# Expert stage of a mixture-of-experts layer: one overflow block moves from the conditional tail into the pipelined loop

**Trace summary.** One profiled execution on the slowest core, in us unless ns is written; L12 is line 12 of the kernel. 1 busy time (PEld: TensorE's weight loads), 2 busy tenths in 40 slices (PEclk: granted clock), 3 DMA queues, 4 the chain that ended last, 5 costly groups with the idle time before them and its releaser, 6 DMA issues. The chain is left out here.

```text
span 3391.9 us, 38077 instructions
## 1 busy us (share of the span) xinstructions
PE 2937.9 (87%) x14651; PEld 2444.2 (72%) x14651; DVE 1618.3 (48%) x1581; ACT 1167.7 (34%) x1304; POOL 795.8 (23%) x679
## 2 busy tenths in 40 slices
PE   6997889999989977999699778888799379999992
PEld 3775658888878755888678777788477368888882
DVE  2888332222232433000208755555341369888985
ACT  4110331111112223121225333333320267778773
POOL 4220142222200004221112155556521210000002
PEclk8998889999999988999899999999799589999996
DMA  3100164222133412321221211110240199999994
GB/s 107 51 18 13 37 247 173 74 74 71 53 124 130 150 31 75 99 93 61 91 78 60 75 53 32 43 43 25 97 127 27 56 355 418 410 414 414 413 418 182
DMA packets 250613, 467.42 MB, mean 138 GB/s; under 512 B 15785, under 2 KB 178945, under 8 KB 225169
## 3 DMA queue, kind: packets, MB, share of 16 engines
q1 hardware_dynamic: 220897, 356.72, 29.4%
q0 software_dynamic: 21264, 78.45, 5.8%
q10 hardware_dynamic: 8352, 30.94, 2.3%
HBM read 374.53 MB, written 91.52 MB: 137 GB/s over the span
## 5 line engine op out<-in xcount | busy, mean ns | idle before, releaser
L2514 DVE TENSOR_TENSOR ex_w_lo<-xT,ex_w_hi 128x2048 fp32r<-128x2048 f32 x132 | 302.1, 2290 | 69.5 <-ACT ex_w_hi L2454 65.3
L2454 ACT ACTIVATE ex_w_hi<-xT 128x2048 fp32r<-128x2048 f32 x132 | 252.5, 1915 | 103.1 <-PE ps L104 56.7
L102 PE MATMUL ps<-hT_hi,ff_w_hi 128*128 128x512 f32 x704 | 277.9, 395 | 10.8 <-POOL hT_lo L322 10.7
L104 PE MATMUL ps<-hT_hi,ff_w_lo 128*128 128x512 f32 x704 | 276.5, 393 | 0.0
L103 PE MATMUL ps<-hT_lo,ff_w_hi 128*128 128x512 f32 x704 | 276.3, 392 | 0.0
L102 PE MATMUL ps<-ex_w_hi,ex_X_hi 128*128 128x512 f32 x528 | 212.1, 402 | 16.0 <-DVE ex_X_lo L2519 16.0
L104 PE MATMUL ps<-ex_w_hi,ex_X_lo 128*128 128x512 f32 x528 | 208.5, 395 | 0.0
L103 PE MATMUL ps<-ex_w_lo,ex_X_hi 128*128 128x512 f32 x528 | 208.1, 394 | 0.0
L97 POOL TENSOR_TENSOR ff_w_lo<-ff_w,ff_w_hi 128x1024 fp32r<-128x1024 f32 x44 | 105.2, 2392 | 335.1 <-ACT ff_w_hi L92 335.1
L444 DVE SCALAR_TENSOR_TENSOR y<-mx_u,par,y 128x1024 f32 x120 | 175.5, 1462 | 17.4 <-DVE y L444 1.2
L102 PE MATMUL ps<-hT_hi,ga_w_hi 128*128 128x512 f32 x448 | 176.7, 394 | 2.9 <-POOL hT_lo L322 2.9
(11 more groups left out here) (445 smaller groups left out, 7277.2 us busy)
## 6 DMA issues: line engine op xcount, KB each, us to landing
xT<-in_w_up_dram SPq DMA_DIRECT2D x66, 1024.0 KB, 9.4
ex_raw<-in_w_gate_dram SPq DMA_DIRECT2D x62, 1024.0 KB, 9.1
xT<-in_w_down_dram SPq DMA_DIRECT2D x62, 1024.0 KB, 9.8
scr_y<-ff_zero POOLq DMA_DIRECT2D x1, 24576.0 KB, 75.9
dn_w<-in_w_down_dram SPq DMA_DIRECT2D x44, 512.0 KB, 3.5
scr_y<-ex_yo POOLq DMA_DIRECT2D x33, 512.0 KB, 8.6
ga_w<-in_w_in_dram SPq DMA_DIRECT2D x28, 512.0 KB, 4.0
ff_w<-in_w_gate_dram SPq DMA_DIRECT2D x22, 512.0 KB, 3.9
```

The costliest lines, as they stand in the source:

```text
L102: pe.matmul(out, w_hi, x_hi, start=start, stop=False)
L104: return pe.matmul(out, w_lo, x_hi, start=False, stop=stop)
L2454: act.activation(w.hi[:, n % PART, :], raw[n % RAW], ACT.Copy).then_inc(rounded, 1)
L2514: dve.tensor_tensor(w.lo[:, n % PART, :], raw[n % RAW], w.hi[:, n % PART, :], ALU.subtract).then_inc(split, 1)
```

**Timings so far.**

| what | before |
|---|---|
| median of three runs | 3389.46 us (3388.74 to 3389.48) |
| profiled execution: own time, span | 3393.63 us, 3391.9 us |
| TensorE busy, whole span | 2937.9 us (87%) |
| TensorE busy from 3000 to 3200 us | 200.00 of 200.00 us, granted clock 1.00 |
| DMA share and rate from 3000 to 3200 us | 1.01, 414 GB/s |
| TensorE busy from 3306.3 to 3347.2 us | 25.90 of 40.90 us, granted clock 0.85 |
| DMA share and rate from 3306.3 to 3347.2 us | 0.16, 64 GB/s |
| median of a weight piece, from issue to landing | 9.1 (gate), 9.4 (up), 9.8 us (down) |
| stores of a block's output, `scr_y<-ex_yo` | 33 |

**Reference program.**

```python
def hierarchical_moe(h, rg_w, rg_b, re_w, re_b, w_gate, w_up, w_down):
    ...
    expert_ids = grp[:, None] * EXPERTS_PER_GROUP + top_i
    A = T * TOP_K_FINE
    ...
    counts = jnp.bincount(e_flat, length=N_EXPERTS)
    padded = ((counts + MOE_BLOCK - 1) // MOE_BLOCK) * MOE_BLOCK
    ...
    def expert_block(args):
        xb, e = args
        a = xb @ w_gate[e].astype(xb.dtype)
        u = xb @ w_up[e].astype(xb.dtype)
        return (jax.nn.silu(a) * u) @ w_down[e].astype(xb.dtype)

    y_buf = lax.map(expert_block, (x_buf, blk_expert)).reshape(P, d)
    y_s = (y_buf[dest].astype(jnp.float32) * w_s[:, None]).astype(h.dtype)
    out = jnp.zeros((T, d), h.dtype).at[tok_s].add(y_s)
```

**Modification.** A constant `ALWAYS = N_EXPERT + 1` takes the place of `N_EXPERT` in the loops of all engines, so that 33 blocks run in the pipeline. The 33rd is the first further block; it is computed whatever `count` is. Its expert is read by SyncE between the loads of the last fixed blocks, and its weights are loaded through that register by `load_of`, which is the old loop of `further` moved into a function. The conditionals begin with the second further block (`nested(1)`).

```diff
@@ -2258,10 +2258,12 @@
 
 
 
+
     PIECE = 4 * FE
     RAW, PART = 6, 4
     GATE, UP, DOWN = range(3)
-    N_STATIC = 6 * N_EXPERT
+    ALWAYS = N_EXPERT + 1
+    N_STATIC = 6 * ALWAYS
     with ExitStack() as ctx:
         loaded = semaphores(nc, K, *[f"ex_w_in{r}" for r in range(RAW)])
         rounded, split, used = semaphores(nc, K, "ex_w_rounded", "ex_w_split", "ex_w_used")
@@ -2288,8 +2290,8 @@
 
         def nth(kind, b):
 
-            if b >= N_EXPERT:
-                return N_STATIC + 6 * (b - N_EXPERT) + 2 * kind
+            if b >= ALWAYS:
+                return N_STATIC + 6 * (b - ALWAYS) + 2 * kind
             if kind == DOWN:
                 return min(6 * b + 8, N_STATIC - 2)
             return max(6 * b - 2, 0) + 2 * kind
@@ -2306,7 +2308,7 @@
                     with eng.If(count > o):
                         block(N_EXPERT + o)
                         nested(o + 1)
-            nested(0)
+            nested(1)
 
         with nc.Block(no_gpsimd_drain=True) as block:
 
@@ -2319,23 +2321,30 @@
                             sync.wait_ge(split, n - RAW + 1)
                         sync.dma_start(raw[n % RAW], views[kind][:, e, c * PIECE:(c + 1) * PIECE]).then_inc(loaded[n % RAW], 16)
 
+                def load_of(e, kind, b):
+                    for c in range(2):
+                        n = nth(kind, b) + c
+                        sync.wait_ge(split, n - RAW + 1)
+                        sync.dma_start(raw[n % RAW].rearrange("p (a n) -> p a n", a=1),
+                                       views[kind][:, bass.ds(e, 1), c * PIECE:(c + 1) * PIECE]
+                                       ).then_inc(loaded[n % RAW], 16)
+
                 for b in range(N_EXPERT):
                     load(GATE, b, b)
                     load(UP, b, b)
                     if b:
                         load(DOWN, b - 1, b - 1)
+                e = sync.value_load(experts[0:1, 0:1], min_val=0, max_val=N_EXPERT - 1)
+                load_of(e, GATE, N_EXPERT)
+                load_of(e, UP, N_EXPERT)
                 load(DOWN, N_EXPERT - 1, N_EXPERT - 1)
+                load_of(e, DOWN, N_EXPERT)
 
                 def further(b):
                     o = b - N_EXPERT
                     e = sync.value_load(experts[0:1, o:o + 1], min_val=0, max_val=N_EXPERT - 1)
                     for kind in (GATE, UP, DOWN):
-                        for c in range(2):
-                            n = nth(kind, b) + c
-                            sync.wait_ge(split, n - RAW + 1)
-                            sync.dma_start(raw[n % RAW].rearrange("p (a n) -> p a n", a=1),
-                                           views[kind][:, bass.ds(e, 1), c * PIECE:(c + 1) * PIECE]
-                                           ).then_inc(loaded[n % RAW], 16)
+                        load_of(e, kind, b)
                 over(sync, further)
 
             @block.gpsimd
@@ -2355,15 +2364,15 @@
                     gp.wait_ge(sem[b % 2], 16 * (b // 2 + 1))
                 gather(0)
                 gather(1)
-                for b in range(N_EXPERT):
-                    if b + 2 <= N_EXPERT:
+                for b in range(ALWAYS):
+                    if b + 2 <= ALWAYS:
                         gather(b + 2)
                     if b:
                         store(b - 1)
-                store(N_EXPERT - 1)
-                landed(gathered, N_EXPERT)
-                landed(stored, N_EXPERT - 2)
-                landed(stored, N_EXPERT - 1)
+                store(ALWAYS - 1)
+                landed(gathered, ALWAYS)
+                landed(stored, ALWAYS - 2)
+                landed(stored, ALWAYS - 1)
 
                 def further(b):
                     if b + 1 < N_EXPERT + N_OVER:
@@ -2424,17 +2433,17 @@
                         last.then_inc(used, 1)
 
                 turn_x(0)
-                for b in range(N_EXPERT):
+                for b in range(ALWAYS):
                     hidden(GATE, b)
                     if b:
                         turn_a(b - 1)
                     hidden(UP, b)
-                    if b + 1 < N_EXPERT:
+                    if b + 1 < ALWAYS:
                         turn_x(b + 1)
                     if b:
                         down(b - 1)
-                turn_a(N_EXPERT - 1)
-                down(N_EXPERT - 1)
+                turn_a(ALWAYS - 1)
+                down(ALWAYS - 1)
 
                 def further(b):
                     turn_x(b)
@@ -2486,14 +2495,14 @@
                     if b:
                         a_part(b - 1)
                     round(n + 2, n + 3)
-                    if b + 1 < N_EXPERT:
+                    if b + 1 < ALWAYS:
                         x_part(b + 1)
                         if b:
                             round(n + 4, n + 5)
                     if b:
                         y_part(b - 1)
-                a_part(N_EXPERT - 1)
-                y_part(N_EXPERT - 1)
+                a_part(ALWAYS - 1)
+                y_part(ALWAYS - 1)
 
                 def further(b):
                     n = nth(GATE, b)
@@ -2532,18 +2541,18 @@
                 rest(0, 1)
                 x_part(0)
                 rest(2, 3)
-                for b in range(N_EXPERT):
+                for b in range(ALWAYS):
                     n = nth(GATE, b) + PART
                     rest(n, n + 1)
                     if b:
                         a_part(b - 1)
                     rest(n + 2, n + 3)
-                    if b + 1 < N_EXPERT:
+                    if b + 1 < ALWAYS:
                         x_part(b + 1)
                     gated(b)
-                    if b and b + 1 < N_EXPERT:
+                    if b and b + 1 < ALWAYS:
                         rest(n + 4, n + 5)
-                a_part(N_EXPERT - 1)
+                a_part(ALWAYS - 1)
 
                 def further(b):
                     n = nth(GATE, b)
```

**Effect.** About level: a run takes 0.33% less time than it did.

| what | before | after |
|---|---|---|
| median of seven runs | 3389.46 us (3388.67 to 3394.18) | 3379.34 us (3377.25 to 3381.77) |
| ratio, with 95% interval | | 0.9967 (0.9956 to 0.9979) |
| profiled execution: own time, span | 3393.63 us, 3391.9 us | 3379.34 us, 3377.2 us |

The kernel became faster by about 0.33%: the ratio is worth 11.2 us, its interval 7.1 to 14.9 us. The two medians differ by 10.1 us.

What follows compares the result with a forecast made beforehand. The prediction took TensorE to bound the loop of fixed blocks. It summed 3389.46 - 13.0 (overlap in the pipeline) + 0.8 (count read late) = 3377.2 us, between 3373.5 and 3381.

Steps and rivals of the forecast that it cites:

- A block costs 17.77 us in the pipeline: In the loop of fixed blocks, TensorE always busy: copies at 3235.07 and, three blocks later, 3288.39 give 17.77 us each.
- 13.0 us fall away because work in line becomes work in the pipeline: Behind the fixed blocks, the further block's 30.79 us in plain order becomes one 17.77 us turn; last copy 13.0 us sooner.
- All of it lies on the path to the end: At the stage's end, the whole 13.0 us counts, because the combine stage can only gather once the last store landed.
- 0.8 us are given back, as the count is read behind the last landing: Before the combine stage's first gather, GpSimd reads the count only after the last store lands: estimated 0.8 us given back.
- Reading the expert in the middle of SyncE's stream could hold the weights back: In SyncE's stream, late weights expose two 9.4 us landings, pipeline ending about 3396 us; given little chance (slower: 0.02).

**Why the prediction was right.**

**The main cause.** The further block had cost 30.79 us from output copy to output copy, because its steps ran one behind another, after the pipeline had ended. In the pipeline it costs one turn, 17.78 us, in which TensorE is busy all the time. From the first output copy of the stage to the last the changed kernel needs 13.02 us less for the same 33 blocks, and the runs became 11.2 us shorter (ratio 0.9967, interval 0.9956 to 0.9979). Two windows of one turn's length, TensorE busy first, granted clock third from the end; the kernel before in its further block, then the changed one in its pipeline:

```profile
3311.50:3329.27 17.77, 10.06 (x38) 8.02 (x38) 12.02 (x6) 12.23 (x9) 2.85 (x2) 0.71 0.15 60
```

```profile
3286.70:3304.47 17.77, 17.77 (x86) 14.89 (x85) 15.92 (x9) 14.19 (x12) 1.65 (x2) 1.00 1.02 420
```

**"A block costs 17.77 us in the pipeline": right.** A block in the pipeline adds one full turn: in the changed kernel it took 17.78, and its last two steps from copy to copy are as before (14.96 and 8.06 us against 14.96 and 8.07). In the kernel that computes a 34th block, which nobody needs, a full turn again took 17.78. In the turn of the second window above the DMA engines were full (share 1.02), and TensorE still did not wait.

**"13.0 us fall away because work in line becomes work in the pipeline": right, and most of it is accounted for.** TensorE's waits in the further block make 10.0 us (7.7 for the low part of the rows, 0.9 for the gated product, 1.4 for the low part of the activations). The 7.7 show what plain order means; VectorE, kernel before:

```profile
3314.29 4.50 DVE L2514 TENSOR_TENSOR ex_w_lo<-xT,ex_w_hi 128x2048 fp32r<-128x2048 f32 x2 [8.70 <-ACT ex_w_hi L2454]
3318.70 1.22 DVE L2519 TENSOR_TENSOR ex_X_lo<-ps,ex_X_hi 128x1024 fp32r<-128x1024 f32 x1
```

ScalarE did not round the first weights until the output copy of the block ahead was done, though their loads had gone out nearly 24 us earlier; VectorE took 4.50 us for their low parts and only then made that of the rows. A further 2.3 us are the clock: at a granted clock of 0.65 in the wait and 0.60 behind it the first products came at 1.28 us for the three that make one float32 product, in place of 0.68, and with 32 needless products put into the wait the clock stayed at 1.00 and the block took 28.52 us. The remaining 0.8 us of the 13.02 were not told apart. In this wait the clock followed what TensorE did. The 1.28 us for three products of 512 columns are 0.427 us each, the clock's level of 1.2 GHz. The Trainium skill, "TensorE: Matmul & The Clock Gate", section "HAM oscillation — how this bites in real kernels", says that a wait between groups of products can slow the clock, so that the next group starts slow; the traces with and without work in the wait agree. The Trainium skill, "TensorE: Matmul & The Clock Gate", section "Wait — 56ns, not 53.3ns?", gives 426.7 ns from start to start at the low level, as measured here, and 215.7 ns at the high one. At the high level this kernel's products stand 0.68 / 3 = 0.227 us apart; the measurement decides.

**"All of it lies on the path to the end": right.** The first gather of the combine stage comes 14.17 us sooner in the trace (3347.81 to 3333.64), 1.7 of that from the stages ahead, and the span ends 14.7 us sooner.

**"0.8 us are given back, as the count is read behind the last landing": right in kind, a little large.** The step from the last copy to the first gather grew by 0.56 us, from 5.60 to 6.16. With the count read at the start of the stage it fell to 5.36. The reading itself costs about 0.8: from the landing of the last store to the gather it took 1.17 us before, 1.94 in the changed kernel and 1.14 with the count read early. The store landed 0.2 us sooner in the trace of the changed kernel (2.9 us against 3.1), which the forecast could not know. The forecast took 4.89 us from the end of a copy to a gather, from a like path with the reading in it, and some 0.5 for the close of the stage on top; that path took 5.14 (3333.64 - 3328.50), so the close added 0.25.

**"Reading the expert in the middle of SyncE's stream could hold the weights back": did not happen.** From 2800 us on TensorE waits once in the stage, for 1.9 us in the step that ends it, and the loads through the register stand 5.85, 6.50 and 5.97 us behind the pair ahead of them, where those of the further block before had 6.80, 5.00 and 5.97.

**It is not the conditional.** With the 33rd block always computed, but in plain order, the kernel took 1.0005 of the time before (interval 0.9996 to 1.0015), and its last two copies stood 31.36 us apart. Computing the block always only serves to let it be laid into the fixed program. It has a price where the block is not needed, a whole turn: the changed kernel with one needless block more took 1.0019 of the time before (1.0010 to 1.0029), which gives away the gain.

**What a run's time can't settle.** The forecast was 3377.2 us, the median 3379.34. The first output copy of the stage stands between 2768.6 and 2773.6 us in the six traces of this study, though the stages ahead of it are the same in all of them. Such a scatter hides the last 2 us, so that the forecast came this near is in part luck. From that copy to the end of the span it is 618.9 us before and 605.9 after, a difference of 13.0; the profiled execution of the kernel before took 3393.63 us, 4.2 more than its median, and that of the changed kernel was its median. Why the medians of the runs differ by only 10.1 is not shown beyond this scatter, and the interval holds both.

**What to carry to other kernels.**

A block that runs in plain order behind a software pipeline is priced by the distance between two marks in the trace, here the output copies of this block and the one ahead of it, 30.79 us, and not by its work. Moving it into the pipeline leaves the price of one turn of the bounding engine, here 17.78 us, and both numbers can be read from the trace before. Making the conditional unconditional gained nothing by itself here: the gain came from the order that became possible, and one block that the input did not need gave it away again. When an engine's waits are counted, the slow clock behind them belongs to the same bill, here 2.3 us on 10.0.

**What the runs showed of the hardware.**

The clock did not fall after each wait of one length: behind the same wait of 1.86 us in the step that ends the pipeline, with only the down products of its last block left, it stayed at 1.00 in the changed kernel. In the kernel with a 34th block it fell to a mean of 0.57 over 4 us, with products 0.43 us apart, the level of 1.2 GHz, which cost 1.6 us. So the same step took 9.67 us there, and 8.06 to 8.08 us in the other five traces. When the clock rises again differs too: behind the wait of 7.7 us the products were slow for 4.9 us in the kernel before, and for 6.1 us in the kernel that always computes the block in plain order. The Trainium skill, "TensorE: Matmul & The Clock Gate", section "What's actually happening", says that the number of slow products before the clock rises differs from run to run of the same kernel; these two traces fit that, but are two kernels. Reading one number into a GpSimd register at the start of the stage, and not at its end, took 0.80 us off the step to the next stage, with the last store landing 2.9 us after its issue in both traces.
